# Gated linear attention and stick-breaking attention on eight cores: another order of the gate chain, a mask made by TensorE, and a gain put on summed products

## The chip, the cores and the metric

The kernel runs on the 8 cores of one Trainium2 chip (two dies of four cores). Every core runs the same program on its own constants and its own sixteen rows of each block of 128, and nothing is exchanged between cores. The metric is the device time of the slowest core, in microseconds (us); lower is better.

## What is computed

The reference, cut to what the change touches (one layer, 1024 rows of 1024 columns):

```python
h = rmsnorm(x, g_mix)                       # x * rsqrt(mean(x*x)) * g_mix
z = einsum('bsd,de->bse', h, w_in)          # q_a k_a v_a lr_a gate_a q_b k_b v_b gate_b m_a m_b
log_a = log_sigmoid(lr_a @ w_alpha + b_alpha) / 16

# branch A, chunks of 64 rows, 4 heads of 128 key and 256 value columns
b = cumsum(log_a within the chunk)
a_past = (q*exp(b)) . (k*exp(-b));  a_fut = (q*exp(-b)) . (k*exp(b))
o = where(causal, a_past, a_fut) @ v + (q*exp(b)) @ state
state = state*exp(b_last) + (k*exp(b_last - b))^T v

# branch B, 8 heads of 128, strictly causal
zz = q.k / sqrt(128)
log_1m = where(mask, log_sigmoid(-zz), 0)
w = where(mask, exp(log_sigmoid(zz) + sum of log_1m over the later keys before t), 0)
o = w @ v

merged = sigmoid(m_a) * (o_a*silu(gate_a)) @ w_out_gla + sigmoid(m_b) * (o_b*silu(gate_b)) @ w_out_sb
x = x + merged @ w_out
x = x + sigmoid(rmsnorm(x, g_ple) @ w_ple_gate) * (p @ w_ple);  out = rmsnorm(x, g_final)
```

## The kernel before

Each matrix product is done to near float32 accuracy with three passes of float32r: a piece of weights (128x1024, 512 KB) is loaded into a RAW buffer, ScalarE writes its rounded part into HIGH (L1075), VectorE or GpSimd writes the rest over RAW as LOW (L581), and TensorE adds three products. Five RAW and four HIGH buffers go round, with a few more later. SyncE's queue issues all loads in one fixed order and waits, for each, until the buffer's last reader is done (`load`, L525). `on_pool` (L159) says which pieces' LOW is GpSimd's. Every engine's order is written out by hand, so what stands behind a waiting instruction on an engine waits too.

The program goes through these stages, in us of the profile:

- **0 to 46**: x comes in, is scaled by its root mean square and g_mix, turned by TensorE and split (HT); the own rows' GLA queries are made.
- **46 to 116, the keys of branch A** (`keys`, L808; `gla_head`, L1517; `decays` and `own_decays`, L1188 and L1196). For head h TensorE computes the gate's logits (`gate_logits`, L771), ScalarE three functions of them, VectorE a sum and a scan (Y). Then: exp(Y/16), exp(-Y/16) and exp of the distance to the chunk's end on ScalarE, GpSimd's `pick` (L609) that masks the own columns of Y, a sum over eight on VectorE, exp on ScalarE, four products with the head's keys, products with the queries, and the row of queries carried to later blocks (Qs), built block by block by six dependent products (L1586). Only then may TensorE take the head's fifteen score steps (`score_step`, L783): eight for the diagonal blocks, two matmuls each (L792, L794), and seven for the others (L803). In `keys(h)` of h = 2 and 3 the fifteen steps of head h - 2 stand between the products of the first half.
- **116 to 143**: eight pieces of branch B's queries (`half_piece`, L704), with the score steps of heads 2 and 3 between them; **143 to 167**: wk_t pieces.
- **167 to 231, branch B's scores** (`sb_scores`, L917), for blocks g = 7 down to 0, results in areas A and B by turns. ScalarE takes |z|, exp, ln (L1299 to L1303); VectorE adds max(z, 0) (L1636), multiplies the last block by a 0/1 mask (L1638), scans from the right (L1646), subtracts from z (L1648, which frees the area for block g - 2) and caps the last block (L1650); ScalarE takes exp (L1307); TensorE turns the weights; they are split into WT.
- **231 to 363, values** (iterations k = 0 to 7 over slices of 128 columns of x). Slice k of all 1024 rows is loaded anew into hnf (`load_slice`, L537, which for k >= 2 waits until `weigh_gla(k - 2)` is done), scaled by GpSimd in two steps, by the root mean square (L654) and by g_mix (L657), rounded by ScalarE (hnh) and split by VectorE (hnl). TensorE then does in iteration k: `weigh_sb(k)` twice (L954), two gate pieces while there are any (k up to 3, L694), `values(k - 1)` (wvb at L975, then wva at L986, which needs the LOW of piece wva k - 1), `weigh_gla(k)` (L965), and two more gate pieces (k up to 3).
- **363 to 447**: the last gate, the four output products and the results.

VectorE's loop of the values stage, as it stands before:

```python
for k in range(KD):
    for name, _, i in gates_of(k, 0):
        low_pieces(name, i)
    is_full(dve, ("w0", k))
    ...
    frees(v.tensor_copy(wh[k % 2]..., at(("w0", k))...), ("w0", k))
    if k + 1 < KD:
        low_slice(k + 1)
    for name, _, i in gates_of(k, 1):
        low_pieces(name, i)
    is_halved(dve, ("ah", k))
```

Of the kernel before, what the change touches and what calls it, by code (L numbers as in the profile page):

```python
# [29 lines left out]
C_IDENT, C_BEFORE, C_CAP, C_MASKS, C_MINE, C_END = 0, 128, 256, 384, 640, 648  # L30


def core_constants(core):
# [16 lines left out]
def hybrid_block(nc, consts, x, x_own, p_own, g_mix, w_in, wk_t, w_alpha, b_alpha, g_gla_out, w_out_gla, w_out_sb,  # L50
# [179 lines left out]
    Y, ytmp, eb, enb, ke, ke128, Qs = [[place(f"{n}{i}", [P, T], R1 + 28 * i + 4 * j) for i in range(2)]  # L230
                                       for j, n in enumerate(("Y", "ytmp", "eb", "enb", "ke", "ke128", "Qs"))]
# [27 lines left out]
    gple, ggla = place("gple", [P, D], R3 + 7.125), place("ggla", [P, D], R3 + 11.125)  # L259
# [5 lines left out]
    hnf = [place(f"hnf{i}", [P, NB, P], R1 + 48 - 8 * i) for i in range(2)]  # L265
    hnl = [place(f"hnl{i}", [P, NB, P], R1 + 48 - 8 * i, F32R) for i in range(2)]
    hnh = [place(f"hnh{i}", [P, NB, P], R1 + 52 - 8 * i, F32R) for i in range(2)]
    gmix2 = place("gmix2", [P, D], R1 + 56)
# [22 lines left out]
    with ExitStack() as ctx:  # L291
# [137 lines left out]
        def frees(ins, name):  # L429
# [80 lines left out]
        def _(sy):  # L510
# [41 lines left out]
            is_full(sy, ("w", 7, 1))
            sy.dma_start(gmix2[:, :], g_mix.partition_broadcast(P)).then_inc(gmix2_in, 16)
            is_full(sy, ("w", 6, 1))
            load_slice(0)
# [16 lines left out]

        def scores_of(a, m):
# [1242 lines left out]
```

## Time and profile before

| | |
|---|---|
| median of 3 runs | 449.78 us (449.14 to 451.44) |
| profiled execution, span of the slowest core (core 6) | 447.5 us (its own device time is not listed apart; the runs lie 1.6 to 3.9 us above the span) |
| spans of the eight cores | 442.0 to 447.5 us |
| TensorE matmul busy | 399.1 us, 89% |
| VectorE busy | 264.3 us, 59% |
| ScalarE busy | 226.8 us, 51% |
| GpSimd busy | 197.5 us, 44% |
| moved by DMA | 69.24 MB, 155 GB/s in the mean |

Times in the rows are us from the start of the span on core 6. PE is TensorE, PEld its weight loads, DVE VectorE, ACT ScalarE, POOL GpSimd, SPq the queue of SyncE; PEclk is the granted share of TensorE's clock (1.00 is 2.4 GHz, 0.50 is 1.2 GHz). A float32 matmul stands as two records (x2), a float32r one as one. Idle time of an engine that is not the bottleneck costs nothing by itself.

### The profile page before, as it was taken

The page shows a single profiled execution, that of the slowest core. Times are in us where ns is not written, and L with a number is a line of the kernel's source. Part 1 is how long each engine was busy: PE and PEld are TensorE (multiplying, and loading weights), DVE is VectorE, ACT ScalarE, POOL GpSimd, SP SyncE. Part 2 cuts the span into 40 slices and gives each one's busy share as a digit, 9 for nine tenths or more (in the row PEclk, how much of TensorE's full clock was granted, in tenths as well). Part 3 has the DMA queues.
Part 4 walks back from the last instruction along what each step waited for, and adds up shares of the span by engine and source line. Part 5 has one row for each costly group of instructions (what it writes and reads, how often), then busy time and mean ns, then how long its engine had stood idle before and what let it go on. Part 6 is the DMA issues. An engine that isn't in the chain of part 4 may idle for free.

```text
span 447.5 us, 6577 instructions; the slowest of 8 cores (442.0 to 447.5 us)
## 1 busy us (share of the span) xinstructions
PE 399.1 (89%) x2222; PEld 345.5 (77%) x2222; DVE 264.3 (59%) x303; ACT 226.8 (51%) x341; POOL 197.5 (44%) x84
## 2 busy tenths in 40 slices
PE   0799999889999989899889999999999999678783
PEld 0676888678888968798769989899989987466673
DVE  2476789996771460658984353431211269679894
ACT  2897553461463550457565353323124397746474
POOL 4667453442262220234900606505347577485570
PEclk9999999956999999999999999999999999969998
DMA  7992511100497894012410766644428889989801
GB/s 175 324 234 69 141 47 48 40 7 4 112 290 201 233 300 135 1 40 56 142 47 1 242 188 224 197 129 115 139 66 273 273 205 291 301 263 293 288 7 48
DMA packets 36884, 69.24 MB, mean 155 GB/s; under 512 B 3250, under 2 KB 15922, under 8 KB 36852
## 3 DMA queue, kind: packets, MB, share of 16 engines
q1 hardware_dynamic: 36564, 68.57, 52.6%
q8 instruction: 18, 0.29, 0.3%
q10 hardware_dynamic: 288, 0.26, 0.2%
q14 instruction: 14, 0.11, 0.1%
HBM read 68.30 MB, written 0.52 MB: 154 GB/s over the span
## 4 chain that ended last, share of the span: by engine, by line
PE 49%; DVE 17%; DMA 10%; issue 9%; ACT 7%; SPq 4%; POOL 2%; DVEq 0%; ACTq 0%; POOLq 0%
PE psT L954 10%; PE psC L694 7%; PE psT L965 6%; PE psA L924 4%; DMA RAW<-in_w_in 4%; PE psA L816 3%; DVE LOW L581 3%; DMA RAW<-in_w_out_gla 3%; PE psB L975 3%; SPq L520 2%; PE psB L924 2%; PE psA L986 2%; PE psB L717 2%; DVE T L1646 2%; PE psA L717 2%
## 5 line engine op out<-in xcount | busy, mean ns | idle before, releaser
L581 POOL TENSOR_TENSOR LOW<-RAW,HIGH 128x1024 fp32r<-128x1024 f32 x48 | 131.5, 2748 | 189.9 <-ACT HIGH L1075 189.9
L1075 ACT ACTIVATE HIGH<-RAW 128x1024 fp32r<-128x1024 f32 x90 | 91.5, 1053 | 25.8 <-DMA RAW<-in_w_in 15.4
L581 DVE TENSOR_TENSOR LOW<-RAW,HIGH 128x1024 fp32r<-128x1024 f32 x42 | 76.0, 1828 | 18.3 <-ACT HIGH L1075 18.2
L954 PE MATMUL psT<-WT,hnh 128*128 128x512 f32 (+1 forms) x192 | 50.0, 347 | 0.8 <-DVE hnl L1442 0.8
L954 PEld LDWEIGHTS psT<-WT,hnh 128*128 128x128 f32 x192 | 34.0, 188 | 5.2 <-issue 0.9
L954 PE MATMUL psT<-WT,hnl 128*128 128x512 f32 (+1 forms) x96 | 33.2, 346 | 0.0
L924 PE MATMUL psA<-HT,QP 128*128 128x512 f32 (+1 forms) x144 | 28.5, 356 | 3.1 <-DVE T L1648 2.5
L924 PEld LDWEIGHTS psA<-HT,QP 128*128 128x128 f32 x144 | 23.7, 189 | 8.0 <-issue 4.4
L694 PE MATMUL psC<-HIGH,hTo 128*128 128x512 f32 x96 | 28.8, 399 | 0.0
L924 PE MATMUL psB<-HT,QP 128*128 128x384 f32 (+2 forms) x144 | 24.6, 328 | 1.4 <-DVE T L1648 1.4
L1442 DVE TENSOR_TENSOR hnl<-hnf,hnh 128x1024 fp32r<-128x1024 f32 x8 | 9.8, 1224 | 26.4 <-ACT hnh L1075 26.4
L924 PEld LDWEIGHTS psB<-HT,QP 128*128 128x128 f32 x144 | 22.9, 189 | 2.9 <-issue 1.8
L1075 ACT ACTIVATE hnh<-hnf 128x1024 fp32r<-128x1024 f32 x8 | 8.5, 1058 | 31.7 <-POOL hnf L657 31.7
L816 PE MATMUL psA<-HT,HIGH 128*128 128x512 f32 x64 | 24.1, 462 | 0.0
L614 POOL TENSOR_TENSOR ytmp<-Y,cst 128x1024 f32<-128x1024 f32 x4 | 11.6, 2906 | 27.2 <-DVE Y L1531 27.2
L1666 DVE COPY wh<-psT 128x512 f32<-128x512 f32 x8 | 5.5, 692 | 28.5 <-PE psT L954 28.5
L1442 DVE TENSOR_TENSOR ahl<-psT,ahh 128x512 fp32r<-128x512 f32 x8 | 5.5, 691 | 28.1 <-ACT ahh L1075 28.1
L816 PE MATMUL psB<-HT,HIGH 128*128 128x512 f32 x64 | 20.4, 400 | 0.0
L965 PE MATMUL psT<-ATh,hnh 128*128 128x256 f32 (+2 forms) x64 | 20.3, 317 | 0.0
L965 PE MATMUL psT<-ATl,hnh 128*128 128x256 f32 (+2 forms) x64 | 20.3, 317 | 0.0
L965 PE MATMUL psT<-ATh,hnl 128*128 128x256 f32 (+2 forms) x64 | 20.3, 317 | 0.0
L657 POOL TENSOR_TENSOR hnf<-hnf,gmix 128x1024 f32<-128x1024 f32 x8 | 19.1, 2393 | 1.1
(241 smaller groups left out, 949.1 us busy)
## 6 DMA issues: line engine op xcount, KB each, us to landing
RAW<-in_w_in SPq DMA_DIRECT2D x64, 512.0 KB, 6.5
xin<-in_x SPq DMA_DIRECT2D x8, 512.0 KB, 12.1
RAW<-in_wk_t SPq DMA_DIRECT2D x8, 512.0 KB, 5.1
hnf<-in_x SPq DMA_DIRECT2D x8, 512.0 KB, 6.5
RAW<-in_w_out_sb SPq DMA_DIRECT2D x8, 512.0 KB, 8.2
RAW<-in_w_out_gla SPq DMA_DIRECT2D x8, 512.0 KB, 14.4
RAW<-in_w_out SPq DMA_DIRECT2D x8, 512.0 KB, 6.5
RAW<-in_w_ple_gate SPq DMA_DIRECT2D x8, 512.0 KB, 6.1
```

Source lines behind the costliest of these rows:

```text
L581: ins_of(LOW[raw_slot[n]][:, :], raw(n)[:, :], HIGH[high_slot[n]][:, :].bitcast(F32), ALU.subtract).then_inc(w_low[on_pool(n)], 1)
L614: g.tensor_tensor(ytmp[i][:, :].rearrange("p (n e) -> p n e", e=CORES), Y[i][:, :].rearrange("p (n e) -> p n e", e=CORES), mine, ALU.mult) ...
L657: g.tensor_tensor(hnf[k % 2][:, :, :], hnf[k % 2][:, :, :], gain, ALU.mult).then_inc(hn_scaled, 1)
L694: mm = t.matmul(out_, lhs[:, a, k, :], weight(n, b, o + c * BANK, BANK), start=k == 0 and (a, b) == PASSES[0], stop=k == slices - 1 and (a ...
L717: mm = t.matmul(part_of(part)[:, :], lhs[:, a, k, :], weight(n, b, j * BANK + c0 - c * BANK, width), start=k == 0 and (a, b) == PASSES[0], ...
L816: mm = t.matmul(at(("k", h))[:, half * BANK:(half + 1) * BANK], weight(n, a, k * P, P), HT[:, 4 * half:4 * half + 4, b, k, :], start=k == ...
L924: mm = t.matmul(z_of(g, max(g + 1, 2))[:, j * P:e * P], QP[:, g, a, k, :], HT[:, j:e, b, k, :], start=k == 0 and (a, b) == PASSES[0], stop ...
L954: mm = t.matmul(at((name, k))[:, (g - 4 * half) * P:BANK], h_, WT[:, g:4 * half + 4, j, b, :], start=j == 0 and (a, b) == PASSES[0], stop= ...
L965: mm = t.matmul(at(("ah", k))[:, c:w], h_, (ATl if b == LO else ATh)[:, j * w + c:(j + 1) * w], start=j == 0 and (a, b) == PASSES[0], stop ...
L975: mm = t.matmul(at("o_b")[:, h * P:(h + 1) * P], wh[k % 2][:, h, :], raw(n)[:, h * P:(h + 1) * P], start=k == 0 and h % 4 == 0, stop=k == ...
L1075: return s.activation(out_, in_, ACT.Copy, scale=scale)
L1442: return v.tensor_tensor(dst, whole, high.bitcast(F32), ALU.subtract)
```

## The change

Five things change; the line numbers in the rows of the changed program are its own.

**1. The chain of branch A.** ScalarE takes the exponentials at the chunks' ends (eight columns each) first, and reads its own core's columns of Y directly, with an address from a register that holds the core's number, so `pick`, the sum over eight and `own_decays` go. The keys to the block's end become one product of kd with a broadcast (instead of three with an exponential of their own), and Qs comes from four broadcast products with the decays between blocks, which a small scan makes.

```diff
-    for j in range(NB - 3, -1, -1):
-        c = (j + 2) * OWN
-        done_(v.tensor_scalar(Qs[i][:, j * P + c:(j + 1) * P], Qs[i][:, (j + 1) * P + c:(j + 2) * P],
-                              dec[:, j + 1:j + 2], None, ALU.mult))
-        wait(f"q{j}")
+    for j0, j1 in ((0, 3), (3, NB - 1)):
+        for c in range(CPB):
+            shape = [P, j1 - j0, NB - 1 - j0, HALF_OWN]
+            done_(v.tensor_tensor(
+                later[:, j0:j1, j0 + 1:, c * HALF_OWN:(c + 1) * HALF_OWN],
+                from_start[:, :, j0 + 1:, c * OWN:c * OWN + HALF_OWN].to_broadcast(shape),
+                spans[:, j0:j1, j0:, :].to_broadcast(shape), ALU.mult))
...
+    act.wait_ge(consts_in, 16)
+    core_no = nc.s_assert_within(s.value_load(cst[0:1, C_CORE:C_CORE + 1].bitcast(I32)), 0, CORES - 1,
```

On VectorE, head 0 from its scan to its queries stood before like this (Y is the scan, T the masks' tiles further on, numbers are buffers):

```order
L1531 SCALAR_TENSOR_TENSOR Y_92<-newchunk,Y_92 128x1024
L1537 TENSOR_TENSOR ke_100<-Y_92 128x1024
L1543 COPY e0s<-eb_96 128x8
L1544 COPY e1s<-eb_96 128x8
L1545 TENSOR_TENSOR dec<-eb_96 128x8
L1548 TENSOR_REDUCE qi_117<-ytmp_94 128x128
L1554 TENSOR_TENSOR enb_98<-psB,enb_98 128x1024
L1556 TENSOR_TENSOR eb_96<-psB,eb_96 128x1024
L1562 TENSOR_TENSOR ke_100<-psB,ke_100 128x8x64
L1563 TENSOR_TENSOR ke_102<-psB,ke_100 128x8x64
L1566 TENSOR_TENSOR ke_102<-ke_100,e1s 128x8x64
L1573 TENSOR_TENSOR qd_115<-qaT,qd_115 128x8x16
```

and stands now like this:

```order
L1523 SCALAR_TENSOR_TENSOR Y_93<-newchunk,Y_93 128x1024
L1539 TENSOR_TENSOR to_end_107<-e0s_105,to_end_107 128x8
L1542 TENSOR_TENSOR step_109<-cst,to_end_107 128x49
L1545 SCALAR_TENSOR_TENSOR span_111<-step_109,cst 128x49
L1551 TENSOR_TENSOR enb_99<-psB,enb_99 128x1024
L1552 TENSOR_TENSOR eb_97<-psB,eb_97 128x1024
L1554 TENSOR_TENSOR ke_101<-enb_99,to_end_107 128x1024
L1562 TENSOR_TENSOR qd_122<-qaT,qd_122 128x8x16
L1563 TENSOR_TENSOR qi_124<-qaT,qi_124 128x128
L1565 TENSOR_TENSOR qd_122<-qd_122,e0s_105 128x8x8
L1575 TENSOR_TENSOR Qs_103<-qd_122,span_111 128x3x7x8 x2
L1575 TENSOR_TENSOR Qs_103<-qd_122,span_111 128x4x4x8 x2
```

The three products that made ke are one, the reduction is gone, and Qs takes four instructions.

**2. Where TensorE takes gate logits and scores.** The logits of head h + 1 stand inside the second half of `keys(h)`; the first six steps of head h - 1 stand in the second half of `keys(h)`, and its other nine in the first half of `keys(h + 1)`, or between the first three pieces of qb. VectorE does `sums(h)`, `gla_head(h)`, then `take_diag(h - 1)`.

```diff
     for half in range(2):
         for k in range(KD):
+            if half == 1 and k == KD // 2 and h + 1 < GH:
+                gate_logits(h + 1)
...
             if h >= 2 and half == 0:
-                for n_ in range(SCORE_STEPS * k // KD, SCORE_STEPS * (k + 1) // KD):
+                for n_ in range(HERE + k + (k > 0), HERE + k + 1 + (k >= 0)):
                     score_step(h - 2, n_)
+            if h >= 1 and half == 1 and k >= KD - HERE:
+                score_step(h - 1, k - KD + HERE)
...
-    LATE_SCORES = {i: [(GH - 2, range(3 * i, 3 * i + 3))] for i in range(SCORE_STEPS // 3)}
+    LATE_SCORES = {i: [(GH - 2, range(HERE + 3 * i, HERE + 3 * i + 3))] for i in range(3)}
```

TensorE's rows at the start of keys(2), before (psT holds scores, L816 are the keys' products):

```order
L776 MATMUL psC<-lrT,walp 128x512 x2
L816 MATMUL psB<-HT,HIGH_73 128x512 x2
L816 MATMUL psB<-HT,LOW_60 128x512
L792 MATMUL psT<-qd_115,enb_98 128x24
L794 MATMUL psT<-qi_117,eb_96 128x16
L816 MATMUL psB<-HT,HIGH_73 128x512 x2
L816 MATMUL psB<-HT,LOW_60 128x512
```

and now, in the second half of keys(1), with the logits of head 2 in it:

```order
L785 MATMUL psT<-qd_122,enb_99 128x24
L787 MATMUL psT<-qi_124,eb_97 128x16
L768 MATMUL psC<-lrT,walp 128x512 x2
L811 MATMUL psA<-HT,HIGH_73 128x512 x2
L811 MATMUL psA<-HT,LOW_60 128x512
L785 MATMUL psT<-qd_122,enb_99 128x24
L787 MATMUL psT<-qi_124,eb_97 128x16
```

Head 0's scores stand one half of `keys` earlier than before, and the logits stand ahead of the end of the keys instead of behind it.

**3. Branch B's mask.** TensorE adds -1e30 to the barred scores of the last block, with one float32 matmul of the identity by a table; ScalarE writes max(z, 0) as well (Relu, L1297 of the changed program); the scan adds both inputs. VectorE's sum, mask product and cap go.

```diff
+    if k == 1 and j <= g < e:
+        t.matmul(z_of(g)[:, g * P:(g + 1) * P], ident, cst[:, C_BARRED:C_BARRED + P], start=False, ...)
...
+    s.activation(T2[g][:, 0:(g + 1) * P], z_of(g), ACT.Relu).then_inc(z_relu, 1)
...
-    v.scalar_tensor_tensor(out=a, in0=z, scalar=0.0, in1=a, op0=ALU.max, op1=ALU.add).then_inc(sp, 1)
-    v.tensor_tensor(a[:, c:w], a[:, c:w], before, ALU.mult).then_inc(spm, 1)
-    v.tensor_tensor_scan(y[:, ::-1], a[:, ::-1], a[:, ::-1], 0.0, ALU.add, ALU.bypass).then_inc(cum, 1)
+    v.tensor_tensor_scan(y[:, ::-1], a[:, ::-1], y[:, ::-1], 0.0, ALU.add, ALU.add).then_inc(cum, 1)
     frees(v.tensor_tensor(y, z, y, ALU.subtract), ("z", g))
-    v.tensor_tensor(y[:, c:w], y[:, c:w], cap, ALU.min).then_inc(ym, 1)
```

**4. g_mix on the sums.** The slices of x are scaled by the root mean square alone (one GpSimd instruction). g_mix, loaded as one value for each partition, is put on w1 and w0 when they are copied to wh, and on the wva pieces when they are split: ScalarE rounds gain times RAW, and VectorE computes gain times RAW minus HIGH. So the LOW of all eight wva pieces moves from GpSimd to VectorE. The load of the broadcast row gmix2 (512 KB) goes.

```diff
     def on_pool(n):
-        return name in ("ka", "wva") or ...
+        return name == "ka" or ...
...
-    g.tensor_tensor(hnf[k % 2][:, :, :], hnf[k % 2][:, :, :], gain, ALU.mult).then_inc(hn_scaled, 1)
...
+    if name_of[n][0] == "wva":
+        nc.vector.scalar_tensor_tensor(out=LOW..., in0=raw(n)[:, :], scalar=gain_of(n), in1=HIGH...,
+            op0=ALU.mult, op1=ALU.subtract).then_inc(w_low[False], 1)
...
     if k + 1 < KD:
         low_slice(k + 1)
+    if k:
+        low_pieces("wva", k - 1)
     for name, _, i in gates_of(k, 1):
```

VectorE's iterations k = 4 and 5 of the values stage now (wh is w0's copy, hnl the split of the next slice, ahl that of branch A's sums):

```order
L1651 TENSOR_SCALAR wh_145<-psT,gain 128x8x64
L1441 TENSOR_TENSOR hnl_156<-hnf_154,hnh_158 128x1024
L588 SCALAR_TENSOR_TENSOR LOW_60<-RAW_48,gain,HIGH_73 128x1024
L1441 TENSOR_TENSOR ahl_149<-psT,ahh_147 128x512
L1651 TENSOR_SCALAR wh_146<-psT,gain 128x8x64
L1441 TENSOR_TENSOR hnl_155<-hnf_153,hnh_157 128x1024
L588 SCALAR_TENSOR_TENSOR LOW_62<-RAW_50,gain,HIGH_74 128x1024
L1441 TENSOR_TENSOR ahl_150<-psT,ahh_148 128x512
```

The L588 rows are new on this engine, and each stands behind the split of the next slice.

**5. Places and loads.** The slices' buffers lie elsewhere (hnf0 in R3, hnf1 at R1 + 40), so slice 0 is loaded once the wk_t products are done (before: after the weights of block 6 are turned) and is split at step 1 of branch B's loop (before: at step 5); the rows ggla and gple are loaded after it.

## Rows read from the trace of the kernel before

**Rows 1.** Waits of TensorE: line, waited for: us in total, times, longest

```profile
PE psA L924 <- DVE T L1648: 2.5, 2, 1.3
PE psC L776 <- DVE Y L1528: 2.3, 2, 1.8
PE psT L792 <- DVE AT L1603: 1.6, 1, 1.6
PE psB L924 <- DVE T L1648: 1.4, 2, 1.1
PE psT L678 <- DVE WT L1442: 1.1, 1, 1.1
PE psT L954 <- DVE hnl L1442: 0.8, 1, 0.8
```

**Rows 2.** Windows: length, busy PE, PEld, DVE, ACT, POOL, then PEclk, DMA share, GB/s

```profile
88.00:90.00 2.00, 1.67 (x5) 0.86 (x5) 1.90 (x2) 0.00 (x0) 0.00 (x0) 0.78 0.71 252
90.00:100.00 10.00, 8.50 (x31) 7.67 (x32) 9.65 (x16) 7.54 (x9) 4.74 (x2) 0.50 0.00 0
390.00:400.00 10.00, 7.07 (x18) 4.98 (x17) 8.99 (x6) 6.47 (x7) 7.64 (x3) 0.51 0.79 262
```

**Rows 3.** Timeline of TensorE, keys stage: start, us, instruction

```profile
46.24 0.62 PE L816 MATMUL psB<-HT,HIGH 128*128 128x512 f32 x2
...
57.12 0.63 PE L776 MATMUL psC<-lrT,walp 81*128 81x512 f32 x2
...
71.93 0.29 PE L792 MATMUL psT<-qd,enb 128*128 128x24 f32 x2
...
73.51 0.30 PE L792 MATMUL psT<-qd,enb 128*128 128x24 f32 x2
...
78.05 0.57 PE L803 MATMUL psT<-Qs,ke 128*128 128x96 f32 x4
78.41 0.71 PE L816 MATMUL psB<-HT,HIGH 128*128 128x512 f32 x2
...
115.55 0.40 PE L717 MATMUL psB<-HIGH,hTo 128*128 128x512 f32 x1
```

**Rows 4.** Timeline of VectorE in the keys stage

```profile
61.28 1.48 DVE L1566 TENSOR_TENSOR ke<-ke,e1s 128x512 f32<-128x512 f32 x1
...
65.95 2.05 DVE L1586 TENSOR_SCALAR Qs<-Qs,dec 128x16 f32<-128x16 f32 x6
...
82.50 4.15 DVE L1586 TENSOR_SCALAR Qs<-Qs,dec 128x16 f32<-128x16 f32 x6
```

**Rows 5.** Timeline of GpSimd, same stage

```profile
82.75 2.40 POOL L581 TENSOR_TENSOR LOW<-RAW,HIGH 128x1024 fp32r<-128x1024 f32 x1 [1.77 <-ACT HIGH L1075]
```

**Rows 6.** Chain that ended last, at the piece qb 4: start, us, what

```profile
115.79 6.22 DMA RAW<-in_w_in
...
122.14 1.07 ACT HIGH L1075
...
123.35 2.39 POOL LOW L581
...
125.87 1.62 PE psB L717 x6
```

**Rows 7.** Groups by line, TensorE: count | busy us, mean ns | idle before

```profile
L858 PE MATMUL psA<-qbT,RAW 128*128 128x128 f32 x64 | 7.8, 275 | 0.0
```

**Rows 8.** Chain that ended last, in the values stage: start, us, what

```profile
251.57 2.79 PE psC L694 x12
...
302.37 6.58 PE psT L954 x36
308.95 1.78 PE psB L975 x16
...
315.95 6.90 DMA hnf<-in_x
...
325.02 2.42 POOL hnf L657
...
328.69 1.24 DVE hnl L1442
```

More of the change, by code:

```diff
@@ L257, in hybrid_block @@
     T2 = [place(f"T2_{g}", [P, T], R1 + 8 * g + 4) for g in range(NB)]
-    gple, ggla = place("gple", [P, D], R3 + 7.125), place("ggla", [P, D], R3 + 11.125)
+    gple, ggla = place("gple", [P, D], R1 + 48), place("ggla", [P, D], R1 + 52)
     wh = [place(f"wh{i}", [P, SH, P], R1 + 4 * i) for i in range(2)]
@@ L264, in hybrid_block @@
     ATl = place("ATl", [P, NB * (NB * GW + GW)], R2, F32R)
[L265 to L268, printed above, removed]
+    HN_AT = (R3 + 7.125, R1 + 40)
+    hnf = [place(f"hnf{i}", [P, NB, P], HN_AT[i]) for i in range(2)]
+    hnl = [place(f"hnl{i}", [P, NB, P], HN_AT[i], F32R) for i in range(2)]
+    hnh = [place(f"hnh{i}", [P, NB, P], HN_AT[i] + 4, F32R) for i in range(2)]
     ga_raw = place("ga_raw", [P, D], R1 + 60)
@@ L547, in _ @@
                 load(n)
+            with nc.allow_non_contiguous_dma(reason="one gain for each partition"):
+                sy.dma_start(gain[:, :], g_mix.rearrange("(k p) -> p k", p=P)).then_inc(gain_in, 16)
             is_full(sy, ("qp", SH - 1))
+            load_slice(0)
+            is_full(sy, ("w", 6, 1))
             for row, src in ((ggla, g_gla_out.rearrange("h v -> (h v)")), (gple, g_ple)):
                 sy.dma_start(row[:, :], src.partition_broadcast(P)).then_inc(rows_in, 16)
[L552 to L555, printed above, removed]
             is_full(sy, ("w", 5, 1))
@@ L1216, in _ @@
             act.wait_ge(at_clear, 1)
+            act.wait_ge(consts_in, 16)
+            core_no = nc.s_assert_within(s.value_load(cst[0:1, C_CORE:C_CORE + 1].bitcast(I32)), 0, CORES - 1,
+                                         skip_runtime_bounds_check_because="the number of the core, put there by kernel()")
             high_parts("ka", 0)
@@ L1515, in chunks, with sums @@
                 return a.rearrange("p (c t) -> p c t", t=CHUNK)
+            def sums(h):
+                i = h % 2
+                dve.wait_ge(gate_log, 2 * h + 2)
+                frees(v.scalar_tensor_tensor(out=Y[i][:, :], in0=at(("y", h))[:, :], scalar=0.0, in1=ytmp[i][:, :],
+                                             op0=ALU.min, op1=ALU.subtract), ("y", h))
+                is_taken(dve, ("y", h))
+                v.tensor_tensor_scan(Y[i][:, :], newchunk[:, :], Y[i][:, :], 0.0, ALU.mult, ALU.add).then_inc(
+                    gla_done, 1)
             def gla_head(h):
```

211 lines of the change are left out of this document (94 added, 117 removed).

## Prediction

> **What bounds the kernel now.** TensorE is busy for 89% of the span, so only three things can move the time: work that TensorE gets or loses, its waits, and the clock it is granted. I read its waits first [rows 1]. In the stages that the change touches they come to 3.9 us in the keys of branch A (2.3 for Y, 1.6 for AT), 5.0 us in branch B's scores (2.5 and 1.4 for the area that the subtraction L1648 frees, 1.1 for a split of WT) and 0.8 us for a slice of x. Then the windows [rows 2]: within a microsecond of the wait of 1.8 us at 86 the granted clock falls (0.78 over 88 to 90), and it is 0.50, which is 1.2 GHz, from 90 to 100; the timeline [rows 3] shows how far that carries. 390 to 400, behind a wait for weights, has it too (0.51). Last the chains at piece qb 4 and at a slice of x [rows 6, 8], since there a load sets TensorE's next step. All sums stand against the profiled execution, whose span is 447.5; the median of the runs is 2.3 higher.
>
> **Change 1 and 2, the keys of branch A: -10.9.** A k step (three products) takes (57.12 - 46.24)/16 = 0.68; a k step with two diagonal score steps takes 1.58 (71.93 to 73.51), so one such step is 0.45; two of the other score steps take 0.36, one 0.18 [rows 3]. The new stage holds 64 k steps (43.5), 22 diagonal steps (9.9), 14 others (2.5) and four small groups, three pairs of logits and the turned queries, at about 0.5 each, below the row's 0.63 (2.0): 57.9 at full clock. The old stage holds six diagonal steps fewer (2.7), so 55.2, and lasts 115.55 - 46.24 = 69.3; less the 3.9 of waits, 10.2 are left, and this is what the low clock cost. Can the new chain keep up? Head 0 is needed at 46.2 + 11.4 + 0.5 + 7.5 = 65.7, in the second half of keys(1). Its keys are complete at 57.6; two products with them take 1.2 each, the one to the block's end 1.5 to 3.0 (a half of it took 1.48 [rows 4]), the queries about half of one such product (0.7), the four products for Qs 1 to 2, by the 2.05 of six [rows 4]: 63.3 to 65.7. So it is in time or a little late; I allow 0.5. Heads 1 and 2 have some 5 us to spare, as their sums are made ahead of their keys. Y is no longer waited for, since logits are asked for 4 us after the last area was read. Without waits no clock falls: -3.9 - 10.2 + 2.7 + 0.5 = -10.9. Reading the core's number into a register on ScalarE stands in no row; it lies between 0 and 1 us, and ScalarE has 2 us idle before the first logits, so 0.
>
> **The qb pieces behind it: 0, and 1.0 for the clock.** The load of qb 4 is let go when the last keys are done, and it, its HIGH and its LOW take 125.87 - 115.79 = 10.1 [rows 6]. Four pieces at 1.4 and twelve score steps filled that time. Now nine cheaper steps stand there (2.2), so TensorE is at qb 4 after 7.8 and waits 2.5. But six diagonal steps and what was behind them are no longer to be done: qb 7 ends about the same time after the keys in both (10.3 + 5.6 + 1.8 = 17.7 now; 10.3 + 5.6 + 0.5 + 0.9 = 17.3 before), and the next load hangs on that. The wait costs nothing itself, but it can cost the clock; between 0 and 3 us I take 1.0.
>
> **Change 3, branch B's scores: -3.1.** TensorE gets eight float32 matmuls of 128 columns. Two records each at 7.8/64 = 0.12 [rows 7] make 0.24, so +1.9. ScalarE's Relu delays each scan by one activation (1.0 for the widest, as a HIGH of 1.07 [rows 6]); VectorE drops a sum as wide as the subtraction and the mask product ahead of the scan, and the cap behind it. The area is free 1 to 3 us earlier for the wide groups and about 1 us for the narrow ones, against waits of 1.3 and 1.1 each [rows 1]. I take all 5.0 as gone; the bounds are 2 and 5.
>
> **Change 4 and 5, the values: +11.5.** GpSimd loses a product per slice and eight LOWs, ScalarE gets none, VectorE gets eight LOWs: all of that lies beside 85 us of TensorE work and would be free. What is not free is their place. In iteration k VectorE now splits slice k + 1 and only then makes the LOW of wva k - 1, on which `values(k - 1)` waits in that same iteration. Slice k + 1 is loaded when `weigh_gla(k - 1)` ends; call that T. Before, the chain from its load to hnl was 315.95 to 329.93, 14.0; without the product by g_mix (2.42 and a gap) it is 11.5, and with the LOW, like hnl a product of 1024 columns (1.24), and TensorE's start 12.8 [rows 8]. TensorE itself reaches wva at T + 6.6 + 1.8 = T + 8.4, later by 2.8 for each pair of gate pieces in between [rows 8]. There are two pairs at k = 2 and 3 (14.0, no wait), one at k = 1 and 4 (11.2, wait 1.6), none at k = 5 and 6 (wait 4.4). At k = 7 there is no slice, but w0's copy (0.7, half of hnl's width) and the LOW (1.2 and 0.2 to the start) stand against 1.8: 0.3. Together 12.3, less the 0.8 that is waited for the slice now [rows 1], which comes earlier: +11.5. Before, this LOW was GpSimd's, whose queue reached it at once. Behind the waiting VectorE stand that LOW, two gate LOWs and ahl; behind TensorE stands `weigh_gla`, so the next T moves as well and the waits add up. The earlier slice 0 and the new order of ggla, gple and gain on SyncE's queue change nothing: their readers come 10 us or more later. Gains on copies keep their width and cost 0.
>
> **The clock after these waits: +2.4.** A wait of 1.8 was enough in the keys, so two of 4.4 will bring 1.2 GHz. In the keys thin score matmuls followed and it lasted 20 us; here wide ones follow. The nearest row is 390 to 400: ten microseconds at 0.51 are worth 5. I take a quarter, 1.2 each; the bounds are 0 and 5 each. The Trainium skill (TensorE: Matmul & The Clock Gate, Why this matters for your kernels) asks to leave no long idle gaps between bursts of matmuls because the clock goes back to half. By that rule the two waits are certain to cost more than their length, and the trace agrees.
>
> **Sum:** -10.9 + 1.0 - 3.1 + 11.5 + 2.4 = +0.9, a span of 448.4 and a median of 450.7. About 0.5% (2.2 us) is what a measurement of this kernel can tell from no change, so this is no change, made of terms that are each five times larger.
>
> **Rivals.**
> - *The LOW of wva is not late* (faster). If slices land sooner, or VectorE has the LOW done before TensorE asks, 12.3 and 2.4 go: 436.0. Against it: the order of instructions is fixed and the slice cannot be asked for before T. Chance 0.10.
> - *The waits are there but the clock holds* (just faster). 3.4 less: 447.3. For it: two waits of 1.1 and one of 1.3 in branch B left it at 1.00 here, and matmuls around the waits are dense. Chance 0.17.
> - *The clock stays low as long as in the tail* (slower). Place: iterations 5 and 6, and the qb pieces, where diagonal score steps follow the wait. Price 5 for each of the two long waits instead of 1.2: 458.3. It decides from about 2.5 us each. Chance 0.25.
> - *The chain of branch A still comes late* (slower). Two-input products on VectorE slow down beside GpSimd: the same six small products took 2.05 us alone and 4.15 beside a LOW [rows 4, 5]. In the new stage GpSimd makes the LOWs of ka 2, ka 3 and qb 0 one after another just when head 0 is finished. With 3.0 for the product to the block's end and 4.15 for the four of Qs, head 0 is ready at 68.5 and TensorE waits 2.8; then the clock falls as before, of whose 10.2 about half comes back: 458.6. Chance 0.10. The Trainium skill (GPSIMD Engine Reference, Key points) says that GpSimd shares its way to SBUF with VectorE, to the cost of VectorE instructions with two SBUF inputs; by it all of the new products here, which have two, would pay this.
> - *The change does what it says*; that GpSimd's picks go and the steps move is in the order of instructions, so I give the contrary nothing.
>
> **Chances.** Forecast 0.38, rivals 0.10, 0.17, 0.25, 0.10 as above. Faster by over 0.5% (below 447.5) are the first two, 0.27; slower (above 452.0) the last two, 0.35; within it 0.38. The range leaves out the first rival and the outer ends of the slow ones: 444 to 459. The likeliest case's own range is 447.5 to 452.
>
> **What would show it.** Right: the keys last about 58 us at clock 1.00; TensorE waits about 2.5 us for GpSimd's LOW of qb 4; no waits for the subtraction in branch B; waits for VectorE's LOW of about 4.4 us twice and 1.6 us twice at L986's line, each behind a slice of x. Wrong: waits on score steps in keys(1), no waits at the wva products, or low clock for more than some 4 us after them.

## The result: 2.6% slower, and the profile of the changed kernel

The changed kernel takes 460.91 us (460.37 to 462.45, 5 runs), the kernel before 449.21 (448.93 to 451.44, 5 runs): a ratio of 1.0257, 95% interval 1.0226 to 1.0289. The forecast was 450.7, no change, with a range of 444 to 459; the measured time lies outside it. Now and then an execution of any of these kernels, the one before too, has the cores of a die at a lower granted clock and takes longer (the kernel before once 473.25 us, measured beside e5, with a mean of 0.81 to 0.82 on each core of one die); every ratio below leaves such executions out, the medians count them. The profiled execution has a span of 459.1 us on its slowest core, core 0.

First the stages, from the first and last TensorE instruction of each. The slowest core of either profile is compared, and the change set against the forecast's terms:

| stage | before, core 6 | changed, core 0 | difference | forecast |
|---|---|---|---|---|
| start | 46.2 | 45.1 | -1.1 | 0 |
| keys of branch A | 69.5 | 70.9 | +1.4 | -10.9 |
| qb | 27.5 | 27.3 | -0.2 | +1.0 |
| wk | 24.0 | 23.9 | -0.1 | 0 |
| scores of branch B | 64.0 | 60.3 | -3.7 | -3.1 |
| values | 132.2 | 147.1 | +14.9 | +13.9 |
| last gate, outputs | 84.0 | 84.5 | +0.5 | 0 |

The keys miss by 12.3 us, all other stages together by 1.5 the other way. TensorE's waits on core 0 (line, waited for: us in total, times, longest):

```profile
PE psA L983 <- DVE LOW L588: 9.0, 4, 3.8
PE psA L709 <- DVE LOW L592: 7.1, 1, 7.1
PE psT L785 <- DVE Qs L1575: 2.9, 1, 2.9
...
PE psB L709 <- POOL LOW L592: 1.6, 1, 1.6
```

Against [rows 1]: the waits for Y and for AT in the keys have gone, and so have those for the subtraction in branch B. In their place stands one wait for Qs at head 0's first score step (L785), which the sum had left out, and the wait for the LOW of wva (L588), which it had. The wait of 7.1 in the output stage is no new one; before it stood as 3.4 and 2.9. The windows of core 0 (columns as in [rows 2]) show what follows the wait for Qs:

```profile
70.00:87.00 17.00, 17.00 (x58) 14.64 (x57) 10.05 (x18) 6.94 (x10) 2.36 (x1) 0.51 0.12 32
87.00:97.00 10.00, 10.00 (x55) 8.54 (x54) 3.50 (x5) 3.67 (x13) 0.00 (x0) 0.98 0.00 0
...
150.00:170.00 20.00, 20.00 (x119) 18.49 (x118) 10.20 (x14) 9.47 (x15) 4.06 (x2) 0.81 0.91 274
331.00:333.00 2.00, 2.00 (x7) 1.68 (x6) 0.00 (x0) 0.00 (x0) 0.00 (x0) 0.50 0.00 0
```

From 70 to 87 TensorE never stops and has 1.2 GHz (0.51): 58 records in 17 us, where the ten microseconds behind them hold 55. So the waits in the keys went from 3.9 to 2.9 us and the half clock stayed: 17 us of it here and on cores 1 and 7, 20.5 on cores 4 to 6, though only 6.8 and 10.2 on cores 2 and 3, where before it was 13.7 to 20.5. The row at 150 shows a granted clock of 0.81, which the profile of before has nowhere in this stage; it has it on two cores in the last stage, for 15.1 and 17.6 us. e5 below deals with it.

**Why Qs was late.** VectorE's timeline on core 0, head 0's chain:

```profile
57.71 1.22 DVE L1551 TENSOR_TENSOR enb<-psB,enb 128x1024 f32<-128x1024 f32 x1 [5.18 <-PE psB L811]
58.85 1.21 DVE L1552 TENSOR_TENSOR eb<-psB,eb 128x1024 f32<-128x1024 f32 x1
59.99 2.53 DVE L1554 TENSOR_TENSOR ke<-enb,to_end 128x1024 f32<-128x1024 f32 x1
62.44 2.48 DVE L1562 TENSOR_TENSOR qd<-qaT,qd 128x128 f32<-128x128 f32 x1
64.84 2.44 DVE L1563 TENSOR_TENSOR qi<-qaT,qi 128x128 f32<-128x128 f32 x1
67.21 0.21 DVE L1565 TENSOR_TENSOR qd<-qd,e0s 128x64 f32<-128x64 f32 x1
67.52 0.98 DVE L1575 TENSOR_TENSOR Qs<-qd,span 128x168 f32<-128x168 f32 x4
```

and GpSimd's at the same time, the three LOWs of ka 2, ka 3 and qb 0 in three windows that overlap:

```profile
59.02 2.41 POOL L592 TENSOR_TENSOR LOW<-RAW,HIGH 128x1024 fp32r<-128x1024 f32 x1 [7.19 <-ACT HIGH L1072]
...
59.02 5.75 POOL L592 TENSOR_TENSOR LOW<-RAW,HIGH 128x1024 fp32r<-128x1024 f32 x2 [7.19 <-ACT HIGH L1072]
...
61.40 5.74 POOL L592 TENSOR_TENSOR LOW<-RAW,HIGH 128x1024 fp32r<-128x1024 f32 x2
```

The LOWs end at 61.43, 64.77 and 67.14 (59.02 + 2.41, 59.02 + 5.75, 61.40 + 5.74). VectorE's three slow products end at 62.52, 64.92 and 67.28. Two of them have 128 columns and take 2.4 us, as long as a LOW. That is not a slower pace but a turn: VectorE stands until the LOW ends and then needs 0.15 us more. The middle LOW waited as well: 3.37 us instead of 2.4, while ke ran. The products enb and eb, of which one input is in PSUM (psB), keep 1.2 us, eb beside the first LOW. The Trainium skill (SBUF — State Buffer, Who interferes with whom) states that a VectorE instruction with two inputs in SBUF contends with a GpSimd instruction that reads SBUF, that the shared port pair is an exclusive lock, and that the order of issue decides who waits. By that rule qd and qi each wait out a LOW that began before them, and the trace agrees: 2.48 and 2.44 us.

**The values.** The chain that ended last, core 0, iteration 5 (start, us, what):

```profile
316.54 6.17 DMA hnf<-in_x
...
322.85 1.91 POOL hnf L649
...
324.84 1.06 ACT hnh L1072
...
326.06 1.08 issue
327.14 1.29 DVE LOW L588
328.43 0.25 issue
328.67 1.95 PE psA L983 x12
```

(The 1.08 of issue are the split's, hnl.) This is the chain of the forecast, with a load of 6.17 instead of 6.90: a wait of 3.8 instead of 4.4. On core 5 the chain has another start:

```profile
313.99 6.62 PE psT L951 x36
...
320.77 0.06 DVE wh L1651
...
321.44 1.22 DVE hnl L1441
322.65 1.21 DVE LOW L588
323.86 0.25 issue
324.11 1.66 PE psA L983 x12
```

Here the slice is long in place, and VectorE waits for `weigh_sb` instead: w0's copy stands ahead of the split and the LOW. From its end at 320.61 to 324.11 are 3.50, less 1.78 for wvb: a wait of 1.73, in iterations 4, 5 and 6. How long a slice takes differs between cores (min, median, max of the eight loads; core 0 and then core 5 of the changed kernel):

```profile
DMA to landing us min/median/max: 4.8/6.1/6.9
```

```profile
DMA to landing us min/median/max: 3.4/3.6/6.9
```

### The profile page after: what moved, and what is told of

Read it like the earlier page. It is cut to its first block, busy times and chain, and to the rows that moved or that the text cites. A ratio compares the mean times of both kernels' runs of the same rounds, so it can differ in the third digit from the quotient of the medians.

```text
span 459.1 us, 6483 instructions; the slowest of 8 cores (444.6 to 459.1 us)
## 1 busy us (share of the span) xinstructions
PE 409.7 (89%) x2238; PEld 357.7 (78%) x2238; DVE 245.5 (53%) x259; ACT 229.0 (50%) x353; POOL 145.4 (32%) x64
## 4 chain that ended last, share of the span: by engine, by line
PE 68%; DVE 8%; issue 8%; ACT 7%; DMA 7%; POOL 1%; SPq 1%; ACTq 0%; DVEq 0%; POOLq 0%
PE psT L951 9%; PE psC L686 8%; PE psT L962 7%; PE psA L921 6%; PE psB L811 5%; PE psB L921 4%; PE psA L811 4%; DVE LOW L592 3%; PE psA L983 3%; ACT HIGH L1072 3%; PE psC L883 3%; DMA xin<-in_x 3%; DMA hnf<-in_x 3%; PE psB L972 2%; PE psA L709 2%
## 5 line engine op out<-in xcount | busy, mean ns | idle before, releaser
L592 POOL TENSOR_TENSOR LOW<-RAW,HIGH 128x1024 fp32r<-128x1024 f32 x40 | 110.8, 2780 | 161.3 <-ACT HIGH L1072 161.2
L1072 ACT ACTIVATE HIGH<-RAW 128x1024 fp32r<-128x1024 f32 x82 | 83.0, 1054 | 22.7 <-DMA RAW<-in_w_in 12.2
L592 DVE TENSOR_TENSOR LOW<-RAW,HIGH 128x1024 fp32r<-128x1024 f32 x42 | 81.6, 1962 | 15.6 <-ACT HIGH L1072 15.5
L649 POOL TENSOR_TENSOR hnf<-hnf,small 128x1024 f32<-128x1024 f32 x8 | 15.2, 1898 | 127.4 <-DMA hnf<-in_x 127.4
L1628 DVE TENSOR_TENSOR_SCAN T<-T,T 128x1024 f32<-128x1024 f32 (+7 forms) x8 | 11.1, 1392 | 36.6 <-ACT T L1301 36.6
L686 PE MATMUL psC<-HIGH,hTo 128*128 128x512 f32 x96 | 30.3, 417 | 0.0
L921 PE MATMUL psB<-HT,QP 128*128 128x384 f32 (+2 forms) x144 | 25.5, 331 | 0.0
L1072 ACT ACTIVATE ahh<-psT 128x512 fp32r<-128x512 f32 x8 | 4.8, 597 | 41.5 <-PE psT L962 41.5
L811 PE MATMUL psB<-HT,HIGH 128*128 128x512 f32 x64 | 23.6, 453 | 0.0
L1651 DVE TENSOR_SCALAR wh<-psT,gain 128x512 f32<-128x512 f32 x8 | 6.0, 749 | 28.3 <-PE psT L951 28.3
L686 PEld LDWEIGHTS psC<-HIGH,hTo 128*128 128x128 f32 x96 | 18.3, 203 | 3.1
```

The lines of the kernel that those rows point to most:

```text
L592: ins_of(LOW[raw_slot[n]][:, :], raw(n)[:, :], HIGH[high_slot[n]][:, :].bitcast(F32), ALU.subtract).then_inc(w_low[on_pool(n)], 1)
L649: g.tensor_tensor(hnf[k % 2][:, :, :], hnf[k % 2][:, :, :], rs, ALU.mult).then_inc(hn_scaled, 1)
L686: mm = t.matmul(out_, lhs[:, a, k, :], weight(n, b, o + c * BANK, BANK), start=k == 0 and (a, b) == PASSES[0], stop=k == slices - 1 and (a ...
L811: mm = t.matmul(at(("k", h))[:, half * BANK:(half + 1) * BANK], weight(n, a, k * P, P), HT[:, 4 * half:4 * half + 4, b, k, :], start=k == ...
L921: mm = t.matmul(z_of(g, max(g + 1, 2))[:, j * P:e * P], QP[:, g, a, k, :], HT[:, j:e, b, k, :], start=k == 0 and (a, b) == PASSES[0], stop ...
L1072: return s.activation(out_, in_, ACT.Copy, scale=scale)
```

## The experiments

All ran on one chip, later than the result above; whether it is the same chip is not known here. The times are medians. Each ratio, with its 95% interval, is to the kernel before, measured beside it (448.39 us for e1 to e4, 447.45 for e5 to e8, 448.46 for e9 to e11). Where the two disagree the ratio is the better figure. Stages are means over the eight cores of one profiled execution each.

| kernel | us | ratio | keys | qb | B scores | values | last |
|---|---|---|---|---|---|---|---|
| before (its first profile) | | 1 | 68.2 | 27.6 | 64.6 | 131.3 | 83.4 |
| e5 changed kernel again | 459.39 | 1.0234 (1.0170 to 1.0299) | 68.5 | 27.5 | 60.0 | 140.5 | 83.6 |
| e1 GpSimd waits | 447.22 | 0.9950 (0.9921 to 0.9980) | 58.7 | 27.1 | 60.0 | 140.4 | 84.3 |
| e2 LOW of wva first | 446.90 | 0.9953 (0.9920 to 0.9987) | 70.5 | 27.9 | 60.0 | 131.3 | 81.4 |
| e3 both | 438.76 | 0.9680 (0.9588 to 0.9771) | 58.7 | 28.3 | 60.0 | 131.4 | 81.4 |
| e4 before, mask alone | 443.56 | 0.9911 (0.9879 to 0.9942) | 68.4 | 27.1 | 60.7 | 131.3 | 82.0 |
| e6 scores later | 451.90 | 1.0082 (1.0057 to 1.0106) | 65.6 | 27.0 | 60.0 | 139.0 | 83.4 |
| e7 e3, output LOWs on VectorE | 427.63 | 0.9547 (0.9524 to 0.9570) | 58.7 | 27.9 | 60.0 | 131.3 | 73.9 |
| e8 e7, e6 and qb 4 | 422.91 | 0.9432 (0.9382 to 0.9483) | 57.2 | 27.2 | 60.0 | 131.4 | 73.8 |
| e9 e8, LOWs of ga, mb too | 422.00 | 0.9417 (0.9382 to 0.9451) | 57.2 | 26.2 | 60.0 | 131.3 | 74.4 |
| e10 before, output LOWs on VectorE | 441.84 | 0.9848 (0.9808 to 0.9888) | 68.5 | 27.2 | 64.8 | 131.2 | 73.8 |
| e11 e8 again | 423.17 | 0.9441 (0.9412 to 0.9469) | 57.2 | 26.2 | 60.0 | 131.3 | 74.6 |

**e1: GpSimd out of head 0's way.**

```diff
             pool.wait_ge(alpha_part, 2)
+            low_pieces("ka", 1)
+            pool.wait_ge(gla_done, gla_at(0, "far_1"))
             low_pieces("ga", KD - 1)
```

> The changed kernel, but GpSimd starts the LOWs of ka 2, ka 3 and qb 0 only when VectorE has finished head 0's Qs. Theory (VectorE and GpSimd hold each other up): the two products with the queries, 2.48 and 2.44 us beside those LOWs on core 0, and the product to the block's end, 2.53, take under 0.5 and about 1.3; Qs is ready about 63 instead of 68.5, TensorE does not wait the 2.9 to 3.5 us at the first score step of keys(1), and without that wait the granted clock stays up: the keys stage falls from 66 to 72 us to 58 to 61, and the time by 8 to 11 us, to about 450 to 453. Rival A (the chain is simply too long): the products keep their 2.4 us, the wait stays within 0.5 of 3, time unchanged. Rival B (the low clock is due to the thin score matmuls, not to the wait): the wait goes but the clock is still 0.50 for 7 to 20 us in keys(1) and keys(2), time 1 to 3 us lower.

VectorE's timeline, core 0:

```profile
59.71 1.22 DVE L1556 TENSOR_TENSOR ke<-enb,to_end 128x1024 f32<-128x1024 f32 x1
60.84 0.28 DVE L1564 TENSOR_TENSOR qd<-qaT,qd 128x128 f32<-128x128 f32 x1
61.04 0.28 DVE L1565 TENSOR_TENSOR qi<-qaT,qi 128x128 f32<-128x128 f32 x1
61.24 0.22 DVE L1567 TENSOR_TENSOR qd<-qd,e0s 128x64 f32<-128x64 f32 x1
61.57 0.98 DVE L1577 TENSOR_TENSOR Qs<-qd,span 128x168 f32<-128x168 f32 x4
62.46 1.22 DVE L1522 SCALAR_TENSOR_TENSOR Y<-psC,ytmp 128x1024 f32<-128x1024 f32 x1
63.78 3.51 DVE L1525 TENSOR_TENSOR_SCAN Y<-newchunk,Y 128x1024 f32<-128x1024 f32 x1
```

qd and qi fall from 2.48 and 2.44 to 0.28 each, and Qs is ready at 62.6 instead of 68.5. TensorE waits nowhere in the keys, and the stage takes 58.7 us on every core, at full clock throughout (expected 58 to 61); the thin score matmuls alone bring no low clock, so rivals A and B fall. What was taken off head 0 now falls on head 1, where nothing waits: the scan with two inputs in SBUF took 3.51 beside a LOW, not 2.29. The ratio is 0.0284 below that of e5, 12.7 us where 8 to 11 were expected; the time is 3 us below the expected range.

**e2: the LOW of wva ahead of w0's copy and the next split.**

```diff
                 for name, _, i in gates_of(k, 0):
                     low_pieces(name, i)
+                if k:
+                    low_pieces("wva", k - 1)
                 is_full(dve, ("w0", k))
...
                 if k + 1 < KD:
                     low_slice(k + 1)
-                if k:
-                    low_pieces("wva", k - 1)
```

> The changed kernel, but in the values stage VectorE makes the LOW of wva k - 1 first, ahead of w0's copy and of the split of the next slice. Theory (only the place of the LOW makes TensorE wait): no wait at the wva products (9.0 us on core 0, 5.2 on the quickest), no 0.50 behind them; the values stage falls from 137 to 147 us to 131 to 134 on every core, the time by 8 to 13 us, to 448 to 453; the cores come closer together, since the landing of a slice (3.4 to 7 us) no longer matters. Rival A: TensorE then waits for hnl at the next weigh_sb instead, 1 to 4 us in each of k = 4 to 6, and less than half is won. Rival B (the 0.81 clock follows dense work): the waits go, but the granted clock is 0.81 for longer in this stage and takes a third or more of it back.

The values take 131.3 to 131.4 us on all eight cores, without a wait and without low clock, and the ratio is 0.0281 below that of the changed kernel measured again (e5), which is 12.6 us; the time lies 1 us below the expected range. Rival A does not appear. Rival B could not be tried, since no profile of e1 to e11 has the 0.81 clock. That the cores come closer together holds for this stage alone: their spans still differ by 13.6 us (432.8 to 446.4), as the keys keep their low clock. So gains on the sums and VectorE's share of the LOWs cost nothing; only the place of one instruction did.

**e3: both.**

> The changed kernel with both edits, of e1 and of e2. If the two waits are separate, the savings add: 18 to 22 us below the changed kernel, about 440, 2% below the kernel before: keys 58 to 61 us, branch B's scores 60, values 131 to 134. If the 0.81 clock takes the room that the waits leave, it comes out between 441 and 449: the sum of e1's and e2's savings is missed by several us, with more of the span at 0.81.

The savings add within the intervals: by the ratios to e5's 0.0284 for e1 and 0.0281 for e2, together 0.0565, and e3 has 0.0554, give or take 0.009, from only two executions (430.96 and 437.33 us). The stages are those of e1 and e2 side by side, which is the firmer evidence. Whether the 0.81 clock would take some of it could not be seen, as it was absent. At the piece qb 4 core 0 waited 2.6 us in the profiled execution and then had half clock for 20 us (qb: 36.1 us against 25.5 to 29.4 on the others); core 7 of e2 has the same behind a wait of 3.1 us (36.4). That this makes e3's interval wide is likely, not shown.

**e4: the kernel before with branch B's mask by TensorE, Relu and the scan of two inputs, nothing else.**

```diff
-                    v.scalar_tensor_tensor(out=a, in0=z, scalar=0.0, in1=a, op0=ALU.max, op1=ALU.add).then_inc(sp, 1)
-                    v.tensor_tensor(a[:, c:w], a[:, c:w], before, ALU.mult).then_inc(spm, 1)
...
+                    v.tensor_tensor_scan(y[:, ::-1], a[:, ::-1], y[:, ::-1], 0.0, ALU.add, ALU.add).then_inc(cum, 1)
```

> The kernel before with part 3 alone (mask by TensorE, Relu on ScalarE, scan of two inputs; slice 0, gains and branch A as before). Theory: the stage of branch B's scores falls from 64.6 us in the mean of the cores to about 60.3, as in the changed kernel (60.2), no waits for the subtraction: 445 to 446. Rival: what is won there is not won in the time, since slice 0 or the split of WT is late next, or the clock falls to 0.81 in the denser stage: 448 to 450.

64.6 to 60.7 us in the stage (e10, which leaves this stage as before, has 64.8), and 4.0 in the time by the ratio (4.8 by the medians): part 3 is a gain by itself, and it arrives. TensorE's waits in the stage fall from 5.0 us on every core to 0.9, for a split of WT.

**e5: the changed kernel again.**

> The changed kernel itself, on the chip of this call. The four runs of the first call showed no granted clock of 0.81 anywhere, the first profile of the changed kernel had 27 to 78 us of it on each core of one die. If the 0.81 belongs to that chip or hour and not to the kernel, it is absent here too, and the time is the one of e1 plus what its edit saved, 447.2 + 10 = 457, or e2's plus 9 to 12, 456 to 459; the ratio to before is then 1.017 to 1.023 instead of 1.026. If the 0.81 belongs to the changed kernel (waits and bursts by turns), it is here again, and the time is 460 or more.

459.39 us, 1.0234 of before. The first profile of the changed kernel had 15 to 78 us at 0.81 on each core (70 to 78 on one die, not the 27 to 78 of the expectation); none of the eleven profiles of e1 to e11 has it anywhere. So the changed kernel can run without the 0.81, and the 0.81 explains little of the result: the ratio is the same within its interval without it. Nor is it peculiar to this kernel: the kernel before had it too, as the section on the result tells. What brings it stays open. The Trainium skill (TensorE: Matmul & The Clock Gate, Seeing it yourself) describes a third level of 13/16 that a whole die takes when three of its cores run dense matmuls. The level agrees with the traces, 0.81. The rest does not: in the profile of before only cores 2 and 3 of their die had it, and in e1 to e11 eight cores with TensorE busy for 88 to 93% of the span ran without it.

**e6: only three score steps in the second half of `keys`.**

```diff
-            HERE = 6
+            HERE = 3
...
-                            for n_ in range(HERE + k + (k > 0), HERE + k + 1 + (k >= 0)):
+                            for n_ in range(HERE + (SCORE_STEPS - HERE) * k // KD,
+                                            HERE + (SCORE_STEPS - HERE) * (k + 1) // KD):
...
-            LATE_SCORES = {i: [(GH - 2, range(HERE + 3 * i, HERE + 3 * i + 3))] for i in range(3)}
+            LATE_SCORES = {i: [(GH - 2, range(HERE + 4 * i, HERE + 4 * i + 4))] for i in range(3)}
```

> The changed kernel, GpSimd as it is, but only three of a head's score steps stand in the second half of the next keys (HERE = 3), twelve in the first half of the one behind. Head 0's scores are then asked for 3 x (0.68 + 0.45) = 3.4 us later, about 69.1, while Qs is ready at 68.5 as before. Theory (the wait is what brings the low clock): VectorE's products still take 2.4 us each, but there is no wait over 0.5 and no 0.50 clock in keys; keys end at 58 to 61 us; the piece qb 4 is waited for 1.3 us less, as three diagonal steps more stand ahead of it: time 8 to 11 us below the changed kernel, as e1. Rival (the low clock comes from GpSimd's and VectorE's contention itself, or from thin score matmuls in a row): 0.50 for 7 us or more in keys all the same.

Missed: I had followed only the scores. TensorE's timeline on core 5:

```profile
70.94 0.70 PE L768 MATMUL psC<-lrT,walp 81*128 81x512 f32 x2 [3.88 <-DVE Y L1521]
```

The scores are in time now, but the logits of head 2 (L768) want the area that VectorE's Y frees, and Y stands in VectorE's order behind the same delayed chain. The cause is the one of e1 (e8, with both edits, waits nowhere in the keys), and the wait took the next place in the queue. The low clock behind it lasted 3.4 us on four cores, 6.8 on one and 17 to 20 on three; the time is 6.8 us below e5 by the ratios (7.5 by the medians), where 8 to 11 were expected. The rival does not fall by this run, since a wait of 3.9 us stands ahead of the low clock again; e1 is what speaks against it.

**e7: the LOWs of ob, og, wo and pg all on VectorE, in e3.**

```diff
-            name in ("qa", "ga", "mb", "ob", "og", "wo", "pg") and i % 2 == 0)
+            name in ("qa", "ga", "mb") and i % 2 == 0)
```

> e3 (both waits gone), and all LOWs of the four output products (ob, og, wo, pg) are VectorE's instead of every second one GpSimd's. In e3's output stage the two engines' LOWs take turns: 3.36 us for a pair, against 1.21 for one on VectorE alone. Theory (an exclusive path: their times add up): two in a row on VectorE take 2.4 us, the wait for a LOW of ob or og, 3.2 to 6.9 us, falls to 0 to 3, its low clock with it, and the last stage from 81.4 us in the mean to 76 to 79: time 2 to 6 us below e3's. Rival (the loads bound this stage): LOWs are sooner but wait for their pieces, the stage stays within 1 us. Rival (the engines do work side by side and 3.4 is only each one's slower pace): VectorE has twice the work and the stage gets 3 to 8 us longer.

Two LOWs in a row, first in e3 on VectorE and on GpSimd, then in e7 on VectorE (all core 1):

```profile
371.25 6.65 DVE L592 TENSOR_TENSOR LOW<-RAW,HIGH 128x1024 fp32r<-128x1024 f32 x2
...
370.20 6.62 POOL L592 TENSOR_TENSOR LOW<-RAW,HIGH 128x1024 fp32r<-128x1024 f32 x2
```

```profile
351.10 2.35 DVE L592 TENSOR_TENSOR LOW<-RAW,HIGH 128x1024 fp32r<-128x1024 f32 x2
```

In e3 two engines make four LOWs in about 6.7 us, 1.7 each. In e7 one engine makes one in 1.2. Help by GpSimd was a loss of half a microsecond for each LOW. The last stage fell by 7.5 us where 2.4 to 5.4 were expected, the ratio by 0.0133, which is 6.0 us, the upper end of what was expected. (The medians lie 11.1 apart.)

**e8, and e11 again: e7 with HERE = 3 of e6 and qb 4's LOW on VectorE.**

```diff
-        return name == "ka" or name == "qb" and i not in (5, 7) or ...
+        return name == "ka" or name == "qb" and i not in (4, 5, 7) or ...
```

> e3 with the output LOWs of e7, HERE = 3 of e6, and the LOW of qb 4 on VectorE (1.21 instead of 2.4). The wait at qb 4, 1.0 to 3.5 us in e3 and followed there by 3.4 to 20 us of half clock on four cores, should fall by 1.35 + 1.2 to 0 to 1, so that no core has low clock there: 2 to 5 us below e7 on the slowest core, and the runs closer together; about 428 to 434. Rival: head 2's scores, now in part behind qb 2, make take_diag or the LOWs of qb 5 and 7 late, and the wait moves to qb 5.

> e8 again with more rounds, beside e9 and e10: 421 to 425, 0.94 to 0.95 of the kernel before.

Five to six per cent below the kernel before, and by the ratios 5.1 us below e7, at the end of the expected 2 to 5; the 428 to 434 were too high, as e7 was quicker than foreseen. In e8's profile TensorE waits at most 1.6 us in the qb stage on a core; one core still had half clock for 13.7 us there, behind a wait of 1.2 us; none had in e11. The two edits, HERE = 3 and the LOW of qb 4, were not tried apart. The waits of e11, slowest core, with the page's row of the granted clock:

```profile
PE psA L711 <- DVE LOW L592: 4.4, 1, 4.4
```

```profile
PEclk9989999999999999999999999999999999969998
```

Beside the start, where x comes in, one wait of 2.4 to 4.4 us in the output stage is left on every core, and some of at most 2.0 us at the wk_t pieces.

**e9: LOWs of ga and mb to VectorE as well.**

```diff
-            name in ("qa", "ga", "mb") and i % 2 == 0)
+            name == "qa" and i % 2 == 0)
```

> e8, and the even LOWs of ga and mb are VectorE's too, so that from the keys of branch A on GpSimd makes no LOW but those of ka, qb and the first gb. What was won in the output stage came from LOWs that alternated with nothing beside; in the values stage TensorE no longer waits for any LOW. So within 1.5 us of e8 (about 422). Rival (GpSimd's LOWs of mb still delay VectorE where the output stage begins): the last stage 1 to 3 us shorter than e8's 73.8.

422.0 against 423.2 (e11, measured beside it): no difference that the intervals allow. Where no LOW is waited for, the turns cost nothing that these runs can tell.

**e10: e7's edit alone, in the kernel before.**

> The kernel before with one edit: the LOWs of ob, og, wo and pg are all VectorE's. If the turns that VectorE and GpSimd take are what this stage waits for, and not something of the changed kernel, the last stage falls from 83.4 us in the mean to 74 to 77 here as well, and the time by 6 to 10 us, to 438 to 442. Rival: only in e7, where VectorE was free earlier, was it worth anything: 446 to 448.

The last stage falls by 9.6 us (83.4 comes from the first profile of the kernel before; e4, which leaves this stage as before, has 82.0), the time by 6.6. So the gain is not one of the changed kernel alone, and the rival falls. The groups of VectorE's and GpSimd's LOWs (count | busy us, mean ns | idle before), before, slowest core:

```profile
L581 POOL TENSOR_TENSOR LOW<-RAW,HIGH 128x1024 fp32r<-128x1024 f32 x48 | 131.5, 2748 | 189.9 <-ACT HIGH L1075 189.9
...
L581 DVE TENSOR_TENSOR LOW<-RAW,HIGH 128x1024 fp32r<-128x1024 f32 x42 | 76.0, 1828 | 18.3 <-ACT HIGH L1075 18.2
```

and e10:

```profile
L581 POOL TENSOR_TENSOR LOW<-RAW,HIGH 128x1024 fp32r<-128x1024 f32 x32 | 84.4, 2643 | 169.4 <-ACT HIGH L1075 169.4
L581 DVE TENSOR_TENSOR LOW<-RAW,HIGH 128x1024 fp32r<-128x1024 f32 x58 | 75.0, 1333 | 15.9 <-ACT HIGH L1075 15.6 <-DVE Qs L1586 0.2
```

VectorE makes 16 LOWs more and is busy for a microsecond less; what it was busy with before was waiting.

## Why the prediction was wrong

- **The keys of branch A (-10.9).** This step failed, at "so it is in time or a little late; I allow 0.5". The chain was priced with VectorE's products alone, though [rows 4, 5] showed six small ones going from 2.05 to 4.15 beside a LOW. I kept that for a rival at 0.10. What the runs showed in its place is a wait of 2.9 to 3.5 us for Qs and the half clock behind it, both gone in e1. The rival's own numbers, head 0 ready at 68.5 and a wait of 2.8, were measured as 68.5 and 2.9, but that they meet is luck: it gave 4.15 to the four products of Qs, which took 0.98 as the LOWs were over by then, and 0.7 to the two query products, which took 4.9. Its mechanism was right, its place was not. Its price was too low: not half of the 10.2 of low clock came back, but nearly all on six cores, 8.5 on core 0 (and up to 2.2 more at 0.81) and 10.2 on cores 4 to 6; on cores 2 and 3 it was 3.4 and 5.1. (Its 458.6 also counts the allowed 0.5 twice.) With the LOWs out of the way (e1) the stage is 58.7 us, against 57.9 and the allowance in the forecast: the count of TensorE's work was right. With this one step repaired the kernel is at 0.9950 of before, 2.2 us less, where the sum had 0.9 more.
- **qb (+1.0).** The wait of about 2.5 at qb 4 is there: 1.6 on core 0 and up to 3.0. Core 0 lost no clock by it; core 2 lost 5.1 us in this profile, so its place in the sum was fair as a mean over cores, and low for the core that it hits.
- **Branch B's scores (-3.1).** -3.7 here, -3.9 in e4. The waits of 5.0 fell to 0.2 here, as taken, and to 0.9 in e4. The added matmuls were priced too high, at 1.9: where no low or 0.81 clock stood in the stage it went from 64.0 (core 6) to 60.0 (e5) with 4.8 us of waits less, so they cost about 0.8.
- **The values (+11.5, and +2.4 for the clock).** The mechanism was right and shown by e2. On core 0 the waits are 9.0, not 12.3, by the size of one row: I took the load from the one core that I read, 6.9, and it is 5.3 to 6.2 on core 0 here and down to 3.3 on others. At k = 1 a load of 5.3 left no wait. And one link was overlooked: on quick cores the chain starts at w0's copy, which gives 1.73 three times. The two long waits on core 0 were each followed by 3.4 us at 0.50, worth 1.7, where I had 1.2. That +13.9 meets the +14.9 of core 0 is in part luck: against the 131.3 of e2 the stage is 15.8 longer, of which the waits and the half clock are 12.4; the other 3.4 go with some 24 us at 0.81 in this stage, which the forecast did not have. In the mean of the cores the stage grew by 9.4.
- **What cancelled.** The forecast of no change rested on two large terms of opposite sign. The gain failed whole, and the result is about the size of the loss.

## What to carry to other kernels

Before moving work between VectorE and GpSimd, or shortening a chain on VectorE, look at what GpSimd does in those microseconds: an instruction of VectorE with both inputs in SBUF, however small, can cost as much as the LOW of GpSimd that runs beside it (0.28 became 2.4 us here), and a pair of such elementwise instructions shared between them took 3.4 us where VectorE alone needs 2.4. The wait counts as VectorE's busy time in these profiles, so a long busy time is no proof of much work. In an order written by hand, a step that moved between engines must be placed ahead of what its reader does not need; check it against every chain that ends in the instructions ahead of it, a copy as well as a load, and on a slow and on a quick core. And a wait removed is a gain only if no other takes its place: follow all of TensorE's uses of the late engine (scores and areas), as e6 did not.

## What the hardware showed that I had not expected

- The half clock does not follow from a wait's length alone. In the keys of the three kernels that still wait there for Y (before, e4, e10), a wait of about 1.8 us and, 1.3 to 2.2 us behind it, a second of 1.1 to 1.9 for AT came with 13.7 to 20.5 us of 0.50 on all 24 cores; on 12 of them the clock had fallen before the second wait began, so one was enough there. Of 73 waits of 1.7 to 1.8 in the values, with more than 13 us between them, none brought it. Waits of 3.0 to 4.7 in the values brought 3.4 or 6.8 us of it (16 of 19), the 28 of 3.5 to 3.9 in the keys between 3.4 and 20.5 each. Both what follows the wait (thin score matmuls in the keys, wide ones in the values) and how close the next wait stands differ; which of them makes the difference no run here tells.
- Loads of the same 512 KB slice mostly took 3.4 to 3.7 us on some cores and 5.3 to 7 on others, in both kernels; which cores were slow changed between executions. What decides it was not tried.
